# First attention of a two-block layer: the scores of a pair of heads rotate over three PSUM banks instead of two, and the transposes use one bank instead of two

### What does this kernel compute?

```python
def one_block(args):
    qi, ci, bi = args
    s = jnp.einsum('bhqd,bhkd->bhqk', qi, k) * scale
    s = s + ci[..., None] - c[:, :, None, :]
    qpos = bi * Q_BLOCK + jnp.arange(Q_BLOCK)
    s = jnp.where(kpos[None, :] <= qpos[:, None], s, -jnp.inf)
    p = jax.nn.softmax(s, axis=-1)
    return jnp.einsum('bhqk,bhkd->bhqd', p, v)
```

### What does the change do?

The score pair u, u+1 writes banks `u % 3` and `(u+1) % 3` of the three banks 0 to 2. Its wait becomes `fox_e >= u - 1`: the exponential of unit u-1 need not be done, that of u-2 must. All transposes write `bank[3]`, and those of unit u wait for the copy of unit u-1 (`fox_pt >= u`) in place of u-2. Bank 3 held results of the mixer before it, so the wait for their copy (`ml_o_s >= 4`) moves from unit 1 to unit 0. No operation is added or taken away, and the order of the steps stays.

```diff
+        def fox_bank(u):
+            return bank[u % 3]
...
                     if u >= 2:
-                        pe.wait_ge(fox_e, u)
+                        pe.wait_ge(fox_e, u - 1)
                     for e in range(2):
...
-                        pe.matmul(bank[e][:, 0:n], qT[...], kT[...], start=True, stop=False)
+                        pe.matmul(fox_bank(u + e)[:, 0:n], qT[...], kT[...], start=True, stop=False)
...
                 elif kind == "fox_t":
                     pe.wait_ge(fox_n, u + 1)
-                    if u == 1:
+                    if u == 0:
                         pe.wait_ge(ml_o_s, 4)
-                    if u >= 2:
-                        pe.wait_ge(fox_pt, u - 1)
+                    if u >= 1:
+                        pe.wait_ge(fox_pt, u)
                     for b in range(qb + 1):
-                        mm = pe.transpose(bank[2 + u % 2][:, b * P:b * P + P], Pf[u % 4][...], ident)
+                        mm = pe.transpose(bank[3][:, b * P:b * P + P], Pf[u % 4][...], ident)
                     mm.then_inc(fox_t_mm, 1)
```

More of the change, by code:

```diff
@@ L1381, in _ @@
                     if u >= 2:
-                        pe.wait_ge(fox_e, u)
+                        pe.wait_ge(fox_e, u - 1)
                     for e in range(2):
                         r = slice(64 * e, 64 * e + 64)
-                        pe.matmul(bank[e][:, 0:n], qT[r, h // 2, qb * P:qb * P + P], kT[r, h // 2, 0:n], start=True, stop=False)
+                        pe.matmul(fox_bank(u + e)[:, 0:n], qT[r, h // 2, qb * P:qb * P + P], kT[r, h // 2, 0:n], start=True, stop=False)
                     for e in range(2):
                         r = slice(64 * e, 64 * e + 64)
-                        pe.matmul(bank[e][:, 0:n], selfb[r, h + e:h + e + 1].broadcast_to([HD, P]), negB[r, 0:n], start=False, stop=True).then_inc(fox_s_mm, 1)
+                        pe.matmul(fox_bank(u + e)[:, 0:n], selfb[r, h + e:h + e + 1].broadcast_to([HD, P]), negB[r, 0:n], start=False, stop=True).then_inc(fox_s_mm, 1)
                 elif kind == "fox_t":
@@ L1392, in _ @@
                     pe.wait_ge(fox_n, u + 1)
-                    if u == 1:
+                    if u == 0:
                         pe.wait_ge(ml_o_s, 4)
-                    if u >= 2:
-                        pe.wait_ge(fox_pt, u - 1)
+                    if u >= 1:
+                        pe.wait_ge(fox_pt, u)
                     for b in range(qb + 1):
-                        mm = pe.transpose(bank[2 + u % 2][:, b * P:b * P + P], Pf[u % 4][:, b * P:b * P + P], ident)
+                        mm = pe.transpose(bank[3][:, b * P:b * P + P], Pf[u % 4][:, b * P:b * P + P], ident)
                     mm.then_inc(fox_t_mm, 1)
@@ L1867, in _ @@
                         act.wait_ge(fox_t_mm, u - 3)
-                    A(Pf[u % 4][:, 0:n], bank[u % 2][:, 0:n], ACT.Exp, scale=-1.0, bias=nmx[:, u % 4:u % 4 + 1],
+                    A(Pf[u % 4][:, 0:n], fox_bank(u)[:, 0:n], ACT.Exp, scale=-1.0, bias=nmx[:, u % 4:u % 4 + 1],
                       accum_out=rsum[:, 8 * (qb % 2) + h:8 * (qb % 2) + h + 1]).then_inc(fox_e, 1)
@@ L2448, in _ @@
                         dve.wait_ge(mask_ready, 5)
-                    masked(nmx[:, u % 4:u % 4 + 1], bank[u % 2], n).then_inc(fox_m, 1)
+                    masked(nmx[:, u % 4:u % 4 + 1], fox_bank(u), n).then_inc(fox_m, 1)
                 elif kind == "fox_t":
@@ L2456, in _ @@
                         dve.wait_ge(fox_v_mm, 4 * ((u - 6) // 4) + 4)
-                    CP(PTs[u % 6][:, 0:n], bank[2 + u % 2][:, 0:n]).then_inc(fox_pt, 1)
+                    CP(PTs[u % 6][:, 0:n], bank[3][:, 0:n]).then_inc(fox_pt, 1)
                 elif kind == "fox_c":
```

### What did one profiled run look like?

One profiled execution on the slowest core, in us unless ns is written; L12 is line 12 of the kernel. 1 busy time (PEld: TensorE's weight loads), 2 busy tenths in 40 slices (PEclk: granted clock), 3 DMA queues, 4 the chain that ended last, 5 costly groups with the idle time before them and its releaser, 6 DMA issues.

```text
span 1077.5 us, 13675 instructions
## 1 busy us (share of the span) xinstructions
PE 1062.5 (99%) x5375; PEld 846.7 (79%) x5377; DVE 743.0 (69%) x1199; ACT 449.8 (42%) x704; POOL 2.8 (0%) x6
## 2 busy tenths in 40 slices
PE   9999999999999999999999999999999999999997
PEld 6777877866878888888888888887776776888886
DVE  6998877868678887854588745655568536464498
ACT  6512656367542223222222234654357543242264
POOL 0000000000000000000000000000000000000000
PEclk9999999999999999999999999999999999999999
DMA  8422122131213323233422135333120322033223
GB/s 282 126 79 79 42 76 77 42 119 40 80 62 105 117 79 107 59 89 115 139 79 87 51 98 156 79 117 118 44 79 3 116 78 79 1 118 117 82 74 99
DMA packets 100639, 96.64 MB, mean 90 GB/s; under 512 B 5968, under 2 KB 91232, under 8 KB 100576
## 3 DMA queue, kind: packets, MB, share of 16 engines
q1 hardware_dynamic: 99856, 94.71, 27.9%
q0 software_dynamic: 544, 1.05, 0.6%
q10 hardware_dynamic: 176, 0.02, 0.0%
HBM read 93.65 MB, written 2.10 MB: 89 GB/s over the span
## 4 chain that ended last, share of the span: by engine, by line
PE 90%; DVE 5%; ACT 3%; issue 2%; DVEq 0%; ACTq 0%
PE ring L1154 23%; PE ring L1156 23%; PE ring L1155 23%; PE bank L1154 3%; PE bank L1156 3%; PE bank L1155 3%; PE bank L1620 1%; DVE w_lo L2117 1%; PE bank L1318 1%; PE bank L1644 1%; PE bank L1593 1%; PE bank L1250 1%; PE bank L1385 1%; PE bank L1357 1%; DVE bank L2110 1%
## 5 line engine op out<-in xcount | busy, mean ns | idle before, releaser
L1154 PE MATMUL ring<-act_hi,w_hi 128*128 128x512 f32 (+2 forms) x808 | 320.5, 397 | 0.5 <-DVE xT L2492 0.5
L1156 PE MATMUL ring<-act_hi,w_lo 128*128 128x512 f32 (+2 forms) x808 | 313.9, 388 | 0.0
L1155 PE MATMUL ring<-act_lo,w_hi 128*128 128x512 f32 (+2 forms) x808 | 313.6, 388 | 0.0
L1726 ACT ACTIVATE w_hi<-w_raw 128x2048 fp32r<-128x2048 f32 (+5 forms) x95 | 157.9, 1663 | 251.7 <-PE ring L1156 201.0
L2117 DVE TENSOR_TENSOR w_lo<-w_raw,w_hi 128x2048 fp32r<-128x2048 f32 (+4 forms) x100 | 188.0, 1882 | 4.0 <-ACT w_hi L1726 3.8
L1154 PEld LDWEIGHTS ring<-act_hi,w_hi 128*128 128x128 f32 x808 | 151.9, 188 | 36.5 <-issue 3.9
L1155 PEld LDWEIGHTS ring<-act_lo,w_hi 128*128 128x128 f32 x808 | 152.0, 188 | 31.3 <-issue 1.9
L1156 PEld LDWEIGHTS ring<-act_hi,w_lo 128*128 128x128 f32 x808 | 151.8, 188 | 31.4
L1155 PE MATMUL ring<-hidL,w_hi 128*128 128x512 f32 x176 | 68.6, 390 | 0.0
L1154 PE MATMUL ring<-hidH,w_hi 128*128 128x512 f32 x176 | 68.5, 389 | 0.0
L1156 PE MATMUL ring<-hidH,w_lo 128*128 128x512 f32 x176 | 68.5, 389 | 0.0
(11 more groups left out here) (420 smaller groups left out, 1663.1 us busy)
## 6 DMA issues: line engine op xcount, KB each, us to landing
w_raw<-in_w_in SPq DMA_DIRECT2D x30, 1024.0 KB, 5.3
w_raw<-in_w_up SPq DMA_DIRECT2D x22, 1024.0 KB, 5.1
w_raw<-in_w_out SPq DMA_DIRECT2D x6, 1024.0 KB, 5.3
w_raw<-in_w_down SPq DMA_DIRECT2D x8, 768.0 KB, 4.7
w_raw<-in_w_down SPq DMA_DIRECT2D x8, 640.0 KB, 4.3
w_raw<-in_w_in SPq DMA_DIRECT2D x7, 512.0 KB, 4.8
xin<-in_xt SPq DMA_DIRECT2D x8, 256.0 KB, 4.2
xT<-in_xt SPq DMA_DIRECT2D x2, 1024.0 KB, 6.7
```

The costliest lines, as they stand in the source:

```text
L1154: pe.matmul(out, ah, bh, start=(first and n == 0), stop=False)
L1155: pe.matmul(out, ah, bl, start=False, stop=False)
L1156: mm = pe.matmul(out, al, bh, start=False, stop=(last and n == len(pairs) - 1))
L1726: return act.activation(out, src, func, **more)
```

### How long did it take before?

| | |
|---|---|
| time, median of 3 runs | 1079.6 us (1079.48 to 1079.92) |
| the profiled execution's own time | 1079.3 us |
| its span, first to last instruction | 1077.5 us |
| mean granted clock of TensorE, as a share of full speed | 0.998 |
| first attention, from the first score pair to the last values | 195.8 to 274.5 us |
| TensorE busy | 1062.5 us (99%) |
| VectorE busy | 743.0 us (69%) |
| ScalarE busy | 449.8 us (42%) |

### What was predicted before the run?

The prediction took TensorE, busy all the time, to bound the kernel. Its delays, 0.06 + 0.06 + 0.78 + 1.35 = 2.25 us, added to 1079.6 gave 1081.9 us, with a range of 1080.4 to 1083.2.

### Did it help?

New time over old: 1.0025, so close to no change.

The changed kernel takes 1082.6 us (median of 10 runs, 1082.0 to 1082.94) against 1079.81 us (10 runs) before: a ratio of 1.0025, 95% interval 1.0017 to 1.0034. It is slower by 2.8 us; 1081.9 was forecast, with a range from 1080.4 to 1083.2. The profiled execution has a span of 1080.8 us and a time of 1082.64 us; its mean granted clock is 0.999, before 0.998, so the clock doesn't explain the loss.

What follows compares the result with a forecast made beforehand.

Steps and rivals of the forecast that it cites:

- The likeliest case: Late in the stage transposes wait for the previous unit's copy: +2.25 us, 1081.9; chance 0.66 for +1.7 to +2.8.
- more: Rival: new stalls shift VectorE and ScalarE also before 255.9 us and delays add up; +2.9 to +4 us, chance 0.11.
- scan 24: Sign on VectorE: this scan starts not later than before; if late, the prediction is wrong.
- score pair 26: On TensorE, starts at 255.96 instead of 255.90, behind transposes 23 that wait for copy 22: 0.06 us late.
- transposes 25: On TensorE, wait for copy 24 and start at 259.34 instead of 259.22: 0.12 us late.
- filler behind transposes 27: On TensorE, starts at 263.70 instead of 262.80 because transposes 27 wait for copy 26: 0.90 us late.
- values of the last four units: Units 28 to 31 at the stage's end: start at 274.78 instead of 272.53, 2.25 us late.
- The removed wait: Score pairs' wait for an exponential is replaced by transposes' wait for a copy: pair 18 gains 0.1, pair 26 loses 0.06.
- The waits before 255.9 us: Transposes of units 1, 15, 19 and 20 waiting for copies: cost 0, since later waits cover or swallow the delays.
- The waits after it: Transposes 25, 27 and 31 waiting for copies where nothing swallows it: with pair 26's 0.06, 2.25 us in sum.
- The mis-sized term: The time from a copy's end on VectorE to TensorE's start, taken as 0.05 us.
- After the stage: Later waits between VectorE and TensorE move along and give nothing back: the whole 2.25 us stays.

Runs made afterwards that it cites:

- Experiment 1: Changed kernel with scores back in two banks with the wait of before, all transposes still in bank 3: 1082.53 us, ratio 1.0022.
- Experiment 8: Changed kernel with transposes of units 15, 17, 19 and 31 in bank 4 and of 23, 25, 27 in bank 5: 1079.53 us, ratio 0.9998.
- experiment 2: Changed kernel with only the transposes of unit 31 moved to bank 4, which the values of query block 2 have left: 1080.92 us, ratio 1.0010.
- experiment 3: Changed kernel with transposes of units 23, 25 and 27 in idle bank 5, those of unit 31 still in bank 3: 1080.91 us, ratio 1.0011.
- experiment 5: Changed kernel with one filler of six matmuls moved from behind the transposes of unit 27 to ahead of them: 1081.76 us, ratio 1.0016.
- experiment 6: Control: kernel before the change, with one filler of six matmuls moved ahead of the transposes of unit 27: 1080.10 us, ratio 1.0001.

### Why was the prediction right?

The likeliest case came in, step by step; its size was a little small. The time alone doesn't show that: 1082.6 also lies in the band of the rival "more" (1082.5 to 1083.6). The trace tells them apart, since scan 24 is on time and the delays before it didn't add up. Each row is the delay against the kernel before, the one after already less 0.29 us.

| step | forecast | measured |
|---|---|---|
| score pair 26 | 0.06 | 256.32 - 255.90 - 0.29 = 0.13 |
| transposes 25 | 0.12 | 259.77 - 259.22 - 0.29 = 0.26 |
| filler behind transposes 27 | 0.90 | 264.21 - 262.80 - 0.29 = 1.12 |
| values of the last four units | 2.25 | 275.37 - 272.53 - 0.29 = 2.55 |

- **The removed wait.** Right that it would be replaced and not removed. Experiment 1 shows it: with the old score wait the time is the same.
- **The waits before 255.9 us.** Right that they cost nothing; scan 24 starts at 253.91, less 0.29 the 253.6 of the earlier trace rows. Experiment 8 shows the same from the other side: taking waits at units 15 to 20 out gains nothing at the end.
- **The waits after it.** Right in place and order: between weight loads the longest are 1.63 us at unit 31 and 1.48 at unit 27. Experiments 2, 3 and 5 each take out the term they aim at: 1.45 for unit 31; 0.85 for unit 27 covered by a filler; 1.50 for units 23 to 27 together, in which some 0.4 are the gain of the score bank.
- **The mis-sized term** is the 0.05 us from a copy's end to the transposes. The prediction took it from the values behind copy 31 in the earlier trace rows. At these waits it was 0.11 to 0.12 us (above: 0.12, 0.11, 0.12), and it enters four times one after another: 4 x 0.07 = 0.28 of the 0.30 us missing.
- **After the stage.** Right that nothing is given back: a lag of 2.9 us at 312 us, 0.3 of it older than the stage.
- What the medians show beyond the 2.55 us of the stage (2.79 - 2.55 = 0.24) was not traced to anything. Sets of runs scatter by as much: in experiment 6, with the stage as long as before, the medians differ by 1080.10 - 1079.83 = 0.27. The last 0.2 us between 1081.9 and 1082.6 is the kernel before, which measured 1079.81 beside the changed one and not the 1079.6 that the forecast started from.

The advice from the Trainium skill, "Perfetto Trace Analysis", section "Matmuls", to rotate independent groups over different banks, held for both halves once they were separated: taking the rotation from the transposes cost 79.35 - 76.77 = 2.58 us of the stage (experiment 1), and giving it to the scores is worth 0.41 us where nothing else waits.

### What carries over to other kernels?

When a buffer is moved from one rotation to another, put the end of each release beside the start of each next use, for every unit, and mark where little or nothing lies between: a few places (here units 27 and 31) carry most of the cost, 2.55 - 0.26 = 2.29 of 2.55 us. An early delay is free if a later wait on the same engine hangs on something else; a late one is not, so look first at the end of the stage. And a bank doesn't have to be given up for good: banks that a neighbouring step has left for some microseconds removed the loss here without another change.

### What did the runs show of the hardware that was not expected?

The time from the end of a VectorE copy to the first weight load that waited for it was 0.11 to 0.12 us at the transposes of the changed kernel (255.73 to 255.85, 259.66 to 259.77, 263.68 to 263.80, 273.28 to 273.40), but 0.05 us at the values behind copies 30 and 31 (in experiment 2, 273.80 to 273.85). Why the same two engines differ was not tried.
